# Reordering VectorE, ScalarE and load-queue work around the gated MLP of a two-layer decoder

## The edit

- `DOWN_ORDER` swaps its first two entries: position 0 is now tile 0, fetched from DRAM, and position 1 is tile 20, which VectorE has just made.
- At the end of the up-projection VectorE takes `gated_low(0)` ahead of `c11(21)` and `gated(20)`, where it stood behind them.
- SP issues the stores of the last pair sums ahead of the loads of the first three down-projection weight tiles, where it issued them behind.
- `gated_low` of positions 4 and 5 moves from block 7 to block 6: position 4 to the place ahead of the wait for product `a22`, position 5 behind the addition `a11`.
- The first half of a pair's sums moves one column pair earlier, ahead of `taps(j, 1)`; ScalarE's two `act_center` move behind cuts of weights.
- In layer 1's entry the first two pairs of `dve_down` run ahead of their two `dve_norm`.

```diff
-DOWN_ORDER = (FC - 2, 0, 1, 2, 3, FC - 1)
+DOWN_ORDER = (0, FC - 2, 1, 2, 3, FC - 1)
@@ dve_block
             dve_block_add(dve, f, m, "u2", u, f.block_room("s2"))
-            if m == N_BLOCK - 1:
-                dve_gated_low(dve, f, DOWN_SIZES[0])
             dve_block_prod(dve, f, m, "s3")
...
             if m + 2 < N_PAIR:
                 dve_pair_low_half(dve, f, m + 2, 0)
+            elif m == N_BLOCK - 2:
+                dve_gated_low(dve, f, DOWN_SIZES[0])
             dve_block_prod(dve, f, m, "a22")
...
             dve_block_add(dve, f, m, "a11", f.res_of(m, 0, 0), f.block_room("a12"))
             if m + 2 < N_PAIR:
                 dve_pair_low_half(dve, f, m + 2, 1)
-            elif m == N_BLOCK - 1:
+            elif m == N_BLOCK - 2:
                 dve_gated_low(dve, f, DOWN_SIZES[0] + 1)
@@ dve_ffn
                     if after_sums:
-                        dve_pair_t_first(dve, f, (j - PAIR0 - 3) // 2)
                         dve_pair_t_second(dve, f, (j - PAIR0 - 3) // 2)
...
                 dve_hu(dve, f, j)
-                if j == FC - 2:
-                    dve_pair_t_first(dve, f, N_PAIR - 1)
+                if j >= PAIR0 + 2 and j % 2 == 0:
+                    dve_pair_t_first(dve, f, (j - PAIR0 - 2) // 2)
                 dve_taps(dve, f, j, 1)
...
             dve_c21(dve, f, j)
+            dve_gated_low(dve, f, 0)
+            dve_c11(dve, f, j)
             dve_gated(dve, f, j - 1)
-            dve_c11(dve, f, j)
-            dve_gated_low(dve, f, 0)
             dve_c12(dve, f, j)
@@ act_ffn
                     if i == 1:
                         act_p1(act, f, j)
-                        if j > 1:
-                            act_center(act, f, j - 1, 1)
-                    if i == 4 and j < FC - 1:
-                        act_center(act, f, j, 0)
                     if t < N_PROD * FC:
                         act_cut(act, f, t)
...
                     if i == 0:
                         act_silu(act, f, j - 1)
+                    if i == 1 and j > 1:
+                        act_center(act, f, j - 1, 1)
+                    if i == 6:
+                        if j < FC - 1:
+                            act_center(act, f, j, 0)
@@ sp_ffn
             sp_gated_out(sp, f, FC - 3)
+            sp_pair_out(sp, f, N_PAIR - 1)
             for n in range(f.T1, f.T1 + 3):
                 sp_load(sp, n)
-            sp_pair_out(sp, f, N_PAIR - 1)
@@ dve_layer1
-            for d in range(KC + 1):
-                if d < KC:
+            for two in ((0, 1), (2, 3), (4,), (5,), (6,), (7,)):
+                for d in two:
                     dve_down(dve, f, LAST, d)
-                if d:
-                    dve.wait_ge(*down_final(f, d - 1))
-                    dve_norm(dve, 2, d - 1, XB, res[:, d - 1, :])
+                for d in two:
+                    dve.wait_ge(*down_final(f, d))
+                    dve_norm(dve, 2, d, XB, res[:, d, :])
```

## The program it belongs to

```python
def conv_ffn(x, norm_g, w_up, conv_w, conv_b, w_down):
    h = causal_depthwise_conv(rms_norm(x, norm_g) @ w_up, conv_w, conv_b)   # width 3
    g, u = jnp.split(h, 2, axis=-1)                                        # each 1024 x 2816
    return (jax.nn.silu(g) * u) @ w_down
```

## The kernel as it stood

| | |
|---|---|
| median of 3 runs | 2131.97 us (2131.51 to 2133.37) |
| profiled execution: its own time | 2131.97 us |
| span of its profile | 2130.2 us |
| TensorE (PE) busy | 2106.8 us, 99%, 10027 matmuls |
| VectorE (DVE) busy | 1468.4 us, 69% |
| GpSimd (POOL) busy | 1280.7 us, 60% |
| ScalarE (ACT) busy | 890.6 us, 42% |
| granted TensorE clock | 1.00 of full speed |

### Its profile

The page is one execution under the profiler, slowest core; times in us unless marked ns, Lnnn a source line. Parts: engine busy times, 40 slices in busy tenths (PEclk is TensorE's granted clock), DMA queues, the critical chain, the costliest instruction groups (busy, mean ns, idle before and its releaser), DMA issues. The chain is left out here.

```text
span 2130.2 us, 26915 instructions
## 1 busy us (share of the span) xinstructions
PE 2106.8 (99%) x10027; PEld 1732.0 (81%) x10027; DVE 1468.4 (69%) x1545; ACT 890.6 (42%) x1396; POOL 1280.7 (60%) x808
## 2 busy tenths in 40 slices
PE   9999999999999999999999999999999999999999
PEld 8777778788888887887888898887888888878877
DVE  7766777677788888566853244286777888886666
ACT  6555543444434443433344433344443444343331
POOL 2221216787778875678753332256877878755784
PEclk9999999999999999999999999999999999999999
DMA  6210103122233234334321021030223232344432
GB/s 208 60 50 21 55 11 139 30 89 80 92 116 119 89 120 163 133 129 138 133 91 50 30 74 56 30 129 30 78 81 109 90 129 100 117 134 154 149 120 108
DMA packets 57345, 204.19 MB, mean 96 GB/s; under 512 B 6848, under 2 KB 8960, under 8 KB 55168
## 3 DMA queue, kind: packets, MB, share of 16 engines
q1 hardware_dynamic: 47136, 163.22, 23.0%
q10 hardware_dynamic: 10080, 39.24, 5.0%
HBM read 151.81 MB, written 46.43 MB: 93 GB/s over the span
## 5 line engine op out<-in xcount | busy, mean ns | idle before, releaser
L1696 POOL TENSOR_TENSOR w_lo<-w_sum,w_hi 128x512 fp32r<-128x512 f32 x240 | 343.2, 1440 | 208.2 <-ACT w_hi L1690 208.2
L2318 POOL TENSOR_TENSOR w_hi<-w_raw,ones 128x1024 fp32r<-128x1024 f32 x54 | 109.1, 2020 | 488.2 <-PE pj L336 170.3
L1690 ACT ACTIVATE w_hi<-w_sum 128x512 fp32r<-128x512 f32 x240 | 144.8, 626 | 391.8 <-POOL w_sum L1711 209.0
L1696 POOL TENSOR_TENSOR w_lo<-w_raw,w_hi 128x512 fp32r<-128x512 f32 x180 | 246.2, 1381 | 35.5 <-ACT w_hi L1690 35.5
L1765 PE MATMUL pj<-t_hi,w_hi 128*128 128x512 f32 x520 | 204.0, 392 | 2.7 <-DVE ffn_v L1874 2.2
L1765 PE MATMUL pj<-t_hi,w_lo 128*128 128x512 f32 x520 | 202.5, 389 | 0.0
L1765 PE MATMUL pj<-t_lo,w_hi 128*128 128x512 f32 x520 | 202.4, 389 | 0.0
L1840 PE MATMUL dn<-pair,w_hi 128*128 128x512 f32 x512 | 158.2, 390 | 1.1 <-POOL w_lo L1696 1.0
L2320 POOL TENSOR_TENSOR w_lo<-w_raw,w_hi 128x1024 fp32r<-128x1024 f32 x54 | 135.1, 2502 | 4.2
L1765 PE MATMUL pj<-xa_hi,w_hi 128*128 128x512 f32 x348 | 135.5, 389 | 1.6 <-DVE xa_lo L1458 0.9
L1765 PE MATMUL pj<-xb_hi,w_hi 128*128 128x512 f32 x348 | 135.5, 389 | 1.6 <-DVE xb_lo L1458 0.9
(11 more groups left out here) (421 smaller groups left out, 5518.0 us busy)
## 6 DMA issues: line engine op xcount, KB each, us to landing
w_raw<-weights SPq DMA_DIRECT2D x187, 512.0 KB, 3.6
gated_rows<-ffn_gated SPq DMA_DIRECT2D x72, 512.0 KB, 2.9
pair_stage<-gated_rows ACTq DMA_DIRECT2D x16, 1024.0 KB, 6.7
pair_stage<-gated_rows ACTq DMA_DIRECT2D x16, 512.0 KB, 4.5
x_first<-x_t SPq DMA_DIRECT2D x8, 512.0 KB, 7.5
res<-x_t SPq DMA_DIRECT2D x8, 512.0 KB, 6.5
pair_stage<-gated_rows ACTq DMA_DIRECT2D x16, 256.0 KB, 3.5
scratch<-res ACTq DMA_DIRECT2D x8, 512.0 KB, 2.6
```

Of the source, the lines that this page charges most:

```text
L1690: act.activation(f.cut(t, whi), f.source(j, name), ACT.Copy).then_inc(c_high, 1)
L1696: pool.tensor_tensor(f.cut(t, wlo), f.source(j, name), f.cut(t, whi).bitcast(F32), ALU.subtract).then_inc(c_ready, 1)
L2318: pool.tensor_tensor(whi[:, w, :], raw[:, r, :], ones[:, 0:1].to_broadcast([P, D]), ALU.mult).then_inc(w_high, 1)
```

## On the chip

Slower: a run takes 2.4% more time than it did.

| | before | after |
|---|---|---|
| median | 2132.09 us (2131.51 to 2133.37) | 2182.7 us (2181.4 to 2183.55) |
| ratio, 95% interval | | 1.0236 (1.0219 to 1.0253) |
| profiled execution: its own time, span | 2131.97, 2130.2 us | 2179.79, 2178.0 us |
| granted TensorE clock, mean | 1.00 | 0.991 |

A forecast was written before the change was run, and what follows sets the result against it. TensorE, busy 99% of the span, sets the time, so its added waits are paid in full in each layer. 2 x (4.5 at the down-projection's start + 7 at block 6) = 23 us gives 2155 us, between 2142 and 2167.

The forecast's parts named there:

- the reordered centers and sums: Up-projection: ScalarE's moved centers and the earlier pair sums, counted as zero, with up to 4 us either way.
- block 6: VectorE stands at position 4's split until 1018.9; a11 comes late for block 7: about 7.5 us per layer.
- GpSimd runs faster while VectorE stands: Block 6: GpSimd, feeding ScalarE, speeds up while VectorE stands at the split; a11 then done at 1021.5 to 1024.
- the start of the down-projection: Weight loads behind stores delay the staged tile; first product at about 837 instead of 833.2: about 4.5 us per layer with c12.
- The 1 us for c12: Start of the down-projection: c12 now stands behind the split of position 0, 1 us more.
- The other side: Staged tile in time, ScalarE before VectorE at position 4's split; only the targeted waits go: about 2126 us; faster 0.05.
- The small gain forecast at the last two tiles: End of the blocks, the up-projection's or down-projection's last two tiles as targeted: 0.5 us won per layer.

## Afterwards

### Why the prediction was wrong

The direction held; the size didn't: 2155 us was forecast, between 2142 and 2167, and the kernel took 2182.7. The main cause of the loss is that four reorderings each put a wait of ScalarE, VectorE or a load onto a path without slack, while TensorE, 99% busy, had nothing to hide it behind. The four are the late centers, the splits moved into block 6, the loads of weights behind the stores, and the new loop at layer 1's entry: with them undone the kernel took 2133.78 us, against 2131.03 for the kernel before beside it. By stage TensorE lost 21 us at the start of block 7, 15 in the up-projections, 10 at the start of the down-projections and 5 at the entry of layer 1, and won 3 elsewhere. Against the forecast the up-projections add 15.4 us, the start of block 7 5.9 and the entry 4.6.

**Wrong: the reordered centers and sums, counted as zero, with 4 us either way.** The forecast gave no reason for the zero, and the up-projections lost 15.4 us. The lateness of ScalarE's center (its share of the convolution) passes on to VectorE: the center waits behind cuts of weights that wait for GpSimd, VectorE idles 3.00 us for it, and u3, the addition that TensorE needs done for product a22, comes about 1 us late. With the centers put back VectorE idled 0.68 us at the same place, and the up-projections cost 0.1 and -1.5 us. The trace of the kernel before held the sign: GpSimd's sum, which the first of those cuts needs, ended at 772.00, and the center had started at 770.88. A move behind another operation is a move behind that operation's waits. A second theory, that it takes both moves together, fell: the late centers alone did it. With the sums back in their old place and the centers late the kernel took 2195.73 us, so the earlier sums had softened the loss.

**Wrong: the entry of layer 1, left out of the sum.** It cost 4.6 us. The new loop pairs additions and norms only for the first four rows; for the last four it takes away the look-ahead, and each norm waits 1.29 us for ScalarE. With the old loop the stage cost 0.0 us.

**Right in mechanism, too small: block 6.** The forecast was that VectorE would stand at the split of position 4, and that the addition a11 behind it would hold TensorE for about 7.5 us a layer. TensorE waited 8.3 us in each layer, and with the splits put back into block 7 it lost nothing there. What the forecast did not price is the clock: during the idle time the granted clock fell to 0.50, and in layer 0 it stayed there for the first 5 us of the work that followed, so a stall of 8.3 us cost 11.0 and 9.9 us. Over the whole kernel TensorE's busy time grew by 10.6 us for the same matmuls. The forecast's step that GpSimd runs faster while VectorE stands did show: its sum s2 took 1.29 us, and 2.33 us in the kernel before with VectorE busy. The Trainium skill, "GPSIMD Engine Reference", section 8, says that the two share their SBUF interfaces; these two times agree.

**Near in size, in part by luck: the start of the down-projection.** About 4.5 us a layer was forecast: the loads issued behind the stores make the staged tile, which the swap put first, land late, and 1 us more was added for c12, which stands behind the split. In the changed kernel 5.7 and 4.0 us were lost. In layer 0 the queue was the cause: with the loads ahead of the stores again it lost 0.7 us, and 1.5 with the other three parts undone as well. In layer 1 it still lost 2.7 and 3.5 us, with TensorE idle for 3.1 and 2.9 us until the staged tile was there, so most of that layer's loss is not the queue's. The 1 us for c12 did not show: after the first product TensorE waited for nothing more in this stage. What came on top of the waits was the clock, granted at 0.50 from 844 to 850 us, which the forecast left out.

**The other side.** The way to a gain, that the staged tile lands in time and ScalarE is ahead of VectorE in block 6, for 2126 us, did not come about: both waits were there in both layers. The small gain forecast at the last two tiles did: about 1 us a layer, and with the splits put back it was lost again.

**Open.** Two centers were moved, and they were put back together; the trace points to the first (3.00 instead of 0.68 us of idle time) rather than the second (1.93 instead of 1.28 us), but no run parts them. The up-projections of the runs that keep the late centers and the early sums cost between 6.6 and 11.5 us, 15.4 to 20.7 us for both layers, and what makes these stalls vary stays open. No run puts the swap of the first two positions back, or the split of position 0 behind c11: that they make up the 3 us left with the four parts undone is argued from TensorE's waits for the staged tile.

### What to carry to other kernels

When an operation moves on an in-order engine, list what the operations it now stands behind wait for, and follow that wait to the busiest engine through every engine between; a move that looks neutral by its own duration was the second largest loss here. A wait for data that another engine makes belongs where that engine has already made it, and an addition that frees the bottleneck's buffer belongs ahead of it. When such a wait idles TensorE, allow for the clock as well as the wait, from a stretch of a trace in which it has fallen.

### What the runs showed of the hardware

The granted clock fell also behind a short stall. In the changed kernel's first up-projection TensorE waited 2.23 us for u3 of j = 2, up to 460.93, and it was granted 0.50 for the stretch from 462 to 465:

```profile
459.00:462.00 3.00, 1.07 (x4) 0.94 (x5) 2.90 (x5) 0.60 (x1) 2.17 (x2) 0.96 0.00 0
462.00:465.00 3.00, 3.00 (x8) 2.32 (x7) 0.51 (x1) 0.32 (x2) 2.51 (x2) 0.50 0.47 180
```

Up to the end of j = 2 TensorE lost 4.1 us in all, nearly twice the wait. The stalls of about 1 us at odd j left the clock at 1.00. The length of the wait alone doesn't decide it: with the four parts undone TensorE also waited 2.23 us, ahead of the first product of layer 0's down-projection, and 0.65 us soon after, and the granted clock was 1.00 for the stretch from 832 to 842.
